# Another order for the late input projection of a two-layer decoder step

## The edit

The column groups of the late projection go in another order, with the two groups of the values (1 and 5) last. Chunk 5's front is read in step 3, as soon as the unit of the last front group for its tile is stored, and its values in step 4; it is rotated ahead of the levels of step 4, as every other chunk is. Steps 2 and 3 run one unit at place "a2" where they ran two, and step 4 runs two more, at place "d"; ScalarE copies the "c" units of step 4 early, as in the steps ahead of it. The loads of w_out follow the "d" units.

```diff
+LATE_COLS = (0, 2, 3, 4, 6, 7, 8, 9, 1, 5)
+LATE_FRONT = LATE * (GROUPS_B - 3)
...
-PLACES |= {(s, x): n for s in (1, 2, 3) for x, n in (("a1", 2), ("a2", 2), ("c", 2), ("d", 1))}
-PLACES |= {(4, "a1"): 2, (4, "c"): 2}
+PLACES |= {(s, x): n for s, k in ((1, 2), (2, 1), (3, 1)) for x, n in (("a1", 2), ("a2", k), ("c", 2), ("d", 1))}
+PLACES |= {(4, "a1"): 2, (4, "c"): 2, (4, "d"): 2}
...
-                sp.dma_start(wl_raw[G % 2][:], A["w_in"][l, :, G * GROUP_B:(G + 1) * GROUP_B]
+                at = LATE_COLS[G] * GROUP_B
+                sp.dma_start(wl_raw[G % 2][:], A["w_in"][l, :, at:at + GROUP_B]
...
+                def rows_stored(v):
+
+                    n = UNITS_B * l + v
+                    for m in range(n - 2, n + 1):
+                        sp.wait_ge(l_stored[m % 3], late_stored(m))
 
                 def step(s):
...
                     dense(s, "a1")
+                    dense(s, "a2")
+                    if s == 3:
+                        rows_stored(LATE_FRONT)
                     if s == 4:
-                        first_late_rows()
-                    dense(s, "a2")
-                    if s == 4:
+                        dense(s, "c")
+                        rows_stored(UNITS_B - LATE)
                         next_v(5)
-                        dense(s, "c")
-                        late_rows()
-                    if s != 3 and s + 2 < TILES:
+                        dense(s, "d")
+                        load_wo(l, 0)
+                        load_wo(l, 1)
+                        rows_stored(UNITS_B - 1)
+                    if s + 2 < TILES:
                         next_h(s + 2)
...
-                        if step < 4:
+                        if step < 5:
                             dense(step, "c")
...
-                    if f and f.prompt and step >= 4:
+                    if f and f.prompt and step >= 5:
                         dense(step, "c")
...
-                    if g and step != 4:
+                    if g:
                         rotate(g)
                     if f:
...
                         levels(f, h)
-
-                        if step == 4:
-                            rotate(g)
```

More of the change, by code:

```diff
@@ L891, in store_late @@
                 (G, t), n = late_tile(v), UNITS_B * l + v
+                at = LATE_COLS[G] * GROUP_B
                 sp.wait_ge(late_free, n + 1)
-                sp.dma_start(A["hscr"][t * P:t * P + tile_rows(t), G * GROUP_B:(G + 1) * GROUP_B],
+                sp.dma_start(A["hscr"][t * P:t * P + tile_rows(t), at:at + GROUP_B],
                              l_out[n % 3][0:tile_rows(t), :]).then_inc(l_stored[n % 3], 16)
```

## What the kernel has to compute

```python
IN_SPLITS = (RET_HEADS * RET_QK, RET_HEADS * RET_QK, RET_HEADS * RET_V, RET_HEADS * RET_V,
             HG_HEADS * HG_K, HG_HEADS * HG_K, HG_HEADS * HG_V, HG_HEADS * HG_V,
             SWA_HEADS * SWA_HD, SWA_KV * SWA_HD, SWA_KV * SWA_HD)
def _mix_prompt(x, w_in, w_out, sinks, lb, hg_norm_w):
    rq, rk, rv, rg, hq, hf, hi, hgt, sq, sk, sv = _project(x, w_in)
    q_r, k_r = _ret_qk(rq, rk, pos)
    o_r, st_r = _scan_chunks(_ret_chunk, (q_r, k_r, rv), ...)
    logf, k_h = _hg_gates(hf, lb)
    o_h, st_h = _scan_chunks(_hg_chunk, (hq, k_h, hi, logf), ...)
    q_s, k_s = _swa_rope(sq, pos), _swa_rope(sk, pos)
    o_s = _swa_prompt(q_s, k_s, sv, sinks)
    m = _merge(o_r, rg, o_h, hgt, o_s, hg_norm_w, w_out, x.dtype)
```

## Where the time went without the edit

| what | value |
| --- | --- |
| time, median of 3 runs | 2575.82 us (2574.97 to 2575.86) |
| profiled execution, its span | 2577.79 us, 2576.0 us |
| TensorE busy, VectorE, ScalarE, GpSimd | 95%, 63%, 38%, 43% |
| layer 0, 225 to 230 us, in late units | 5.00 us TensorE busy, 43 matmuls |
| layer 0, 360 to 370 us, end of step 4 | 5.32 us TensorE busy of 10, clock 0.95 and 0.71 |
| TensorE's wait for prob in steps 2, 3, 4 of layer 0 | 2.29, 0.35, 0.23 us |
| layer 1: TensorE's wait for rot_k after step 4 | 3.43 us |

### Profiler output for the unedited kernel

One profiled execution on the slowest core, in us unless ns is written; L12 is line 12 of the kernel. 1 busy time (PEld: TensorE's weight loads), 2 busy tenths in 40 slices (PEclk: granted clock), 3 DMA queues, 4 the chain that ended last, 5 costly groups with the idle time before them and its releaser, 6 DMA issues. The chain is left out here.

```text
span 2576.0 us, 45626 instructions
## 1 busy us (share of the span) xinstructions
PE 2448.3 (95%) x18662; PEld 2325.6 (90%) x18662; DVE 1633.6 (63%) x2568; ACT 983.6 (38%) x1779; POOL 1100.7 (43%) x1014
## 2 busy tenths in 40 slices
PE   8999988899999999999999999888999999999997
PEld 8998876688999999999999987666889999999997
DVE  3126778546856567878741377785388555677786
ACT  3236556433322223334332456562442222333342
POOL 0027757621455553444100377674315555443440
PEclk9999999889999999999999999997999999999998
DMA  5443223162233377567533432321722333865864
GB/s 186 151 158 97 93 74 93 52 186 101 76 109 101 100 241 274 198 249 271 189 133 133 161 110 77 94 77 44 217 79 76 108 116 111 316 214 184 296 229 142
DMA packets 290880, 381.06 MB, mean 148 GB/s; under 512 B 29296, under 2 KB 206768, under 8 KB 290640
## 3 DMA queue, kind: packets, MB, share of 16 engines
q1 hardware_dynamic: 290672, 378.14, 44.5%
HBM read 302.46 MB, written 77.66 MB: 148 GB/s over the span
## 5 line engine op out<-in xcount | busy, mean ns | idle before, releaser
L1355 PE MATMUL ps<-hid_hi,wd_hi 128*128 128x272 f32 (+1 forms) x1536 | 439.3, 286 | 6.1 <-DVE hid_lo L3178 6.0
L1357 PE MATMUL ps<-hid_hi,wd_lo 128*128 128x272 f32 (+1 forms) x1536 | 439.2, 286 | 0.0
L1356 PE MATMUL ps<-hid_lo,wd_hi 128*128 128x272 f32 (+1 forms) x1536 | 438.6, 286 | 0.0
L1355 PEld LDWEIGHTS ps<-hid_hi,wd_hi 128*128 128x128 f32 x1536 | 291.1, 189 | 6.8 <-issue 6.8
L1357 PEld LDWEIGHTS ps<-hid_hi,wd_lo 128*128 128x128 f32 x1536 | 291.1, 190 | 0.0
L1356 PEld LDWEIGHTS ps<-hid_lo,wd_hi 128*128 128x128 f32 x1536 | 290.5, 189 | 0.0
L3561 POOL TENSOR_TENSOR wd_lo<-wd_raw,wd_hi 128x2048 fp32r<-128x2048 f32 x38 | 182.8, 4814 | 236.6 <-ACT wd_hi L2374 236.4
L3555 POOL TENSOR_TENSOR wq_lo_S<-ws,wq_hi_S 128x512 fp32r<-128x512 f32 x104 | 194.3, 1877 | 116.2 <-ACT wq_hi_S L2437 116.2
L3533 POOL TENSOR_TENSOR wl_lo<-wl_raw,wl_hi 128x2048 fp32r<-128x2048 f32 x14 | 66.1, 4721 | 382.8 <-ACT wl_hi L2105 382.8
L1356 PE MATMUL ps<-wi_lo,u_hi 128*128 128x320 f32 x600 | 185.5, 309 | 0.0
L1357 PE MATMUL ps<-wi_hi,u_lo 128*128 128x320 f32 x600 | 184.8, 308 | 0.0
(11 more groups left out here) (373 smaller groups left out, 7610.9 us busy)
## 6 DMA issues: line engine op xcount, KB each, us to landing
wd_raw<-in_w_down SPq DMA_DIRECT2D x54, 1024.0 KB, 5.4
hid_raw<-hidscr SPq DMA_DIRECT2D x48, 1056.0 KB, 7.7
wq_raw<-in_w_up SPq DMA_DIRECT2D x26, 1024.0 KB, 5.9
wl_raw<-in_w_in SPq DMA_DIRECT2D x20, 1024.0 KB, 5.1
wi_raw<-in_w_in SPq DMA_DIRECT2D x15, 1280.0 KB, 6.4
hidscr<-h SPq DMA_DIRECT2D x32, 544.0 KB, 8.0
t_keep<-hidscr SPq DMA_DIRECT2D x16, 1056.0 KB, 12.3
hidscr<-h SPq DMA_DIRECT2D x32, 512.0 KB, 7.0
```

The source lines that it names most:

```text
L1355: nc.tensor.matmul(out, a_hi, b_hi, start=start, stop=False, skip_group_check=shared)
L1356: nc.tensor.matmul(out, a_hi, b_lo, start=False, stop=False, skip_group_check=shared)
L1357: return nc.tensor.matmul(out, a_lo, b_hi, start=False, stop=stop, skip_group_check=shared)
```

## Expected

TensorE was taken as close to full in steps 1 to 4, with short waits for the attention chain. Gains of 3 to 3.8 us a layer, 6 to 7.5 in all, less a little, gave 2569.5 us, range 2563.5 to 2576.

## Measured

Run time went up by 0.75%.

| what | before | after |
| --- | --- | --- |
| time, median of 4 runs each | 2575.84 us (2574.97 to 2580.08) | 2602.34 us (2594.99 to 2603.54) |
| ratio to before | 1 | 1.0075, 95% interval 1.0054 to 1.0096 |
| span of the profiled execution | 2576.0 us | 2599.7 us |
| TensorE's wait for rot_k after step 4 | 3.42 and 3.43 us | none |
| TensorE's longest wait for u_lo (L2949) in the mixer | 1.0 and 1.0 us | 13.1 and 13.1 us |

The kernel became slower, by 0.75%. A step is measured here from the first transpose of cat_h that ends the step before it to the one that ends it, in the timeline of TensorE. Both values of a cell are microseconds, layer 0 and layer 1.

The account below looks back on a forecast made before the run.

Parts of the forecast that it names:

- kept a little back: Step 3: a little, unsized, is held back from the 6 to 7.5 us gain because group 8's split delays GpSimd's rotation.
- Step 4, forecast as about even and perhaps 0.6 us better: Last prob transpose to first output unit: about 15 us against 15.3 before; step about even, perhaps 0.6 us better.
- 5.6 us paid for two units: Step 4, just before the window output: the two added late units cost about 5.6 us.
- 1.16, 3.42 and 0.6 us back: Step 4: regains the 1.16 us probT wait, the 3.42 us rot_k wait, some 0.6 us from levels without the clock-lowering gap.
- the wait for s_kT: Step 4: ScalarE's cast of the output weights blocks the s_kT copy, so a wait like the 1.33 us one stays.
- 0.8 us forecast from step 2: Step 2: 0.8 us gained from the removed unit's 2.8 us; the rest becomes a longer wait for prob.
- VectorE's short wait for the scores: Step 2: VectorE idled for TensorE's scores only 0.76 us, used to size that step's gain.
- 2 to 2.4 us forecast from step 3: Step 3: 2 to 2.4 us gained; VectorE waited 0.75 us for scores and 1.33 us before r_a on TensorE.
- the 3 to 3.8 us of the prediction: Whole gain per layer, about 3 to 3.8 us, making 6 to 7.5 us in all.
- The strongest way to lose that was named: Steps 2 and 3: VectorE's chain limits, freed units become waits; step 4 pays 5.6 for 4.6 us: 2579 us; slower chance 0.10.
- The gain that the prediction saw in ending the wait for the rotated keys: Step 4: rotating chunk 5 before its levels regains the 3.42 us wait for rot_k.

## Looking back

### Why the prediction was wrong

The forecast was 2569.5 us, faster; measured were 2602.34 us, ratio 1.0075, beyond the forecast's upper end of 2576 us.

The main cause: with one unit fewer at place a2 of step 2, the ScalarE cast that is bound to late unit 25 (weights of group 7) slid from a2 to place c, behind the softmax; GpSimd, whose program has the subtraction of that group ahead of the levels (its products for HGRN2's gates), waited 16.3 us for it, and TensorE waited 13.1 us in step 3 of each layer for what hangs on those levels. With only that subtraction put behind the levels the ratio to the kernel before fell from 1.0075 to 0.9995 (0.9978 to 1.0013); with only that cast moved, in the kernel before, it rose to 1.0090 (1.0065 to 1.0115).

The step that failed is the one on where the casts and subtractions go. The prediction said that it kept a little back "because the split of group 8 now falls into step 3 and delays GpSimd's rotation there". It asked this for group 8 and not for group 7, one place earlier, for which its sum has no term. A unit that moves takes along the cast that is bound to its number, and GpSimd waits for that in its program order, with everything behind it.

Point by point:

- Step 4, forecast as about even and perhaps 0.6 us better: right in the main. The terms that the prediction named (5.6 us paid for two units; 1.16, 3.42 and 0.6 us back) add up to 0.4 us worse and not to 0.6 us better; what made up for it was the wait for s_kT (the window's keys, transposed), which the prediction let stay at about 1.33 us and which fell to 0.69. From the end of the transposes of prob to the first output unit it took 14.6 us, where 15 were forecast and 15.3 taken before. The waits for probT (1.16 us) and for the rotated keys rot_k (3.42 us) are gone. Steps 4 and 5 together took 69.96 and 69.83 us before, 70.73 and 70.31 us after.
- 0.8 us forecast from step 2: too small. Step 2 fell by 5.94 and 4.32 us, and TensorE's wait for prob, which should have grown from 2.29 us, was gone. The prediction took VectorE's short wait for the scores, 0.76 us, as the limit of what the step could give. It overlooked that VectorE itself was held there: behind GpSimd's subtraction of group 7 one small operation of the softmax took 4.28 us, where it takes 0.17 us without. With the cast alone made late, in the kernel before, the first transpose of prob came 2.05 and 1.76 us earlier in the step; with the unit moved as well it came another 2.87 us earlier, the whole price of a unit. So part of this gain was luck: it came from the same slide that cost 13.1 us in step 3.
- 2 to 2.4 us forecast from step 3: not borne out even with the long wait gone. With that subtraction behind the levels step 3 took 38.69 and 40.98 us, against 38.07 before: the unit taken out gave nothing back. A wait of 2.73 us was left there in both layers, because the subtraction in its new place ran beside VectorE's gates and one gate operation took 3.22 us instead of 0.42 (0.54 in layer 1). How step 3 would go without that was not run.
- The two gains add up to 2.8 to 3.2 us a layer; the 3 to 3.8 us of the prediction are reached only with the 0.6 us of step 4.
- The strongest way to lose that was named was that both freed units turn wholly into waits, 2579 us, or 0.12% above the kernel before. With the subtraction behind the levels the ratio, 0.9995 (0.9978 to 1.0013), does not exclude that size, but step 2 did give its unit back. It is not what made the change slower.
- The gain that the prediction saw in ending the wait for the rotated keys is real: with the new order and the early rotation but the units at their old places the kernel took 2571.15 us, ratio 0.9949 (0.9932 to 0.9967). Against the 0.9995 of the run with the units moved and that subtraction behind the levels this is 0.46%, some 12 us by the ratios and 8.7 us between the medians, lost with the units moved even when the long wait is gone: steps 4 and 5 took 64.5 and 65.9 us with the old places, 72.4 and 71.0 us with the moved units, and steps 2 and 3 gave only 2.9 and 1.2 us of that back. The two runs differ in the place of that subtraction as well, which brought the wait of 2.73 us a layer, so the price of moving the units alone is not shown; old places together with the subtraction behind the levels were not run.

What stays open: the 1.2 and 2.2 us that the changed kernel took longer before step 2. The kernel before with the late cast alone, which has the old order of groups, took 90.6 us in layer 0 and 94.3 us in layer 1 for the same stretch, so they are not clearly the change's. No run bound the cast of group 7 to unit 24, which stays at place a2; whether its weights would be there in time is not shown, since in the kernel before that cast already waited 0.20 us for their load.

### What to carry to other kernels

When work is moved between places of a schedule, list everything that is bound to it by number (casts, splits, loads, copies) and look up the place of each on its own engine; then ask what stands behind it in the program of whoever waits for it. A preparation for later work belongs behind the work that others wait for, not ahead of it: moving one subtraction behind the levels was worth 0.8% here, although it then held VectorE's gates for about 3 us a layer. Changes that are made together are worth timing apart: the half that pays gave 0.5%, and the other half took more than that.

### What the runs showed of the hardware that was not expected

A large GpSimd operation and some of VectorE's small ones did not run side by side here: one ended only when the other was through, either way round. In the changed kernel GpSimd's subtraction started at 312.55, VectorE's lev_x at 312.68, and the lev_x, otherwise 0.28 us, ended at 317.35, just after the subtraction (317.20). In the kernel before, the small softmax operation that started at 269.90 ended at 274.18, the subtraction beside it at 274.16. With the subtraction of group 7 moved behind the levels, VectorE was in a row of lev_x that ended at 304.38 when the subtraction of group 8 started at 301.32, and the subtraction took 7.45 us instead of 4.56: it seems to have got going only when that row was through (304.38 and 4.56 make 308.94; it ended at 308.77). In layer 1 of that run it started at 1582.00, the row ended at 1583.28, and it took 5.72 us. VectorE first, then GpSimd:

```profile
301.45 0.29 DVE L2791 TENSOR_TENSOR lev_x<-g_b 128x128 f32<-128x128 f32 x1
...
304.08 0.30 DVE L2792 TENSOR_TENSOR lev_x<-g_b 128x128 f32<-128x128 f32 x1
```

```profile
301.32 7.45 POOL L3530 TENSOR_TENSOR wl_lo<-wl_raw,wl_hi 128x2048 fp32r<-128x2048 f32 x1 [11.59 <-ACT wl_hi L2105]
```

Not every VectorE operation was held: a mask that started at 305.84, within that subtraction, took its usual 0.48 us. The Trainium skill, page "SBUF — State Buffer", section "SBUF: two separate sides", says that the port pair the two share is an exclusive lock held for the whole instruction, with the other fully blocked; the trace agrees in the first case (lev_x behind the subtraction), and in the case of the 7.45 us the wait covered a row of operations and not one.

TensorE's granted clock was 1.00 (2.4 GHz) from 265.00 to 284.87 us in the changed kernel. After its gap of 13 us it was 0.50, the lower of its two levels (1.2 GHz), in the 2.00 us from 301.80: the first 16 level matmuls took 3.80 us, where 16 in one row at 216.26, in a stretch at 1.00, took 1.98 us.
